# Clearing a stage's semaphores after, instead of before, its last weight refills

## The edit

In SyncE's program, the refills that are issued ahead of a stage's extra loads now stop at the units of the lead instead of three units past it. The clearing of the other pool now follows the refills up to the stage's end plus three units, where it stood ahead of them.

```diff
@@ emit, block.sync
             for st in stages:
                 if st.lead_end is not None:
-                    k.fill(sp, st.lead_end + AHEAD)
+                    k.fill(sp, st.lead_end)
                 if st.loads is not None:
                     st.loads(sp)
-                st.clear(k, sp)
                 if st.end is not None:
                     k.fill(sp, st.end + AHEAD)
+                st.clear(k, sp)
                 if st.stores is not None:
                     st.stores(sp)
```

## What the kernel has to compute

```python
def first_block(x, ...):
    for layer in range(DEPTH):
        h = _rwkv_moba_mixer(x, ...) if layer % 2 == 0 else _dilated_mixer(x, ...)
        x = _layer_norm(DEEPNORM_ALPHA * x + h, ln1_g[layer], ln1_b[layer])
        x = _layer_norm(DEEPNORM_ALPHA * x + _sq_relu_mlp(x, mlp_w1[layer], mlp_w2[layer]),
                        ln2_g[layer], ln2_b[layer])
    return x
...
def second_block(x, ...):
    for l in range(DEPTH):
        h = rmsnorm(x, norm_mix_g[l])
        proj = jnp.einsum('bsd,de->bse', h, w_in[l])
...
        x = x + jnp.einsum('bsd,de->bse', y, w_out[l])
        h = rmsnorm(x, norm_ffn_g[l])
        gu = jnp.einsum('bsd,df->bsf', h, w_ffn_in[l])
        g_ff, u_ff = gu[..., :D_FF], gu[..., D_FF:]
        g_ff = causal_dwconv(g_ff, ffn_conv_w[l], ffn_conv_b[l])
        x = x + jnp.einsum('bsf,fd->bsd', jax.nn.silu(g_ff) * u_ff, w_ffn_out[l])
    return x
```

## The kernel as it stood

| | |
|---|---|
| time, median of 3 runs | 3495.16 us (3493.4 to 3497.01) |
| the profiled execution | 3493.4 us; its span 3491.2 us |
| mean granted TensorE clock | 0.976 |
| TensorE matmuls | 3273.6 us busy, 94% |
| VectorE | 1916.1 us busy, 55% |
| ScalarE | 1185.9 us busy, 34% |
| DMA | 264.81 MB, mean 76 GB/s |
| wait of SyncE in `fill` for `lo_ready` | 3019.5 us in 245 waits |
| chain of waits that ended last | PE 71%, DVE 8%, ACT 3% |

### One profiled run, no edit

How to read it: one execution, slowest core, us unless ns; L and a number is a source line. 1 busy time by engine, 2 the same in 40 slices (tenths; PEclk the granted TensorE clock), 3 DMA queues, 4 the chain that set the end, 5 groups by cost and what they waited for, 6 DMA issues and landing times.

```text
span 3491.2 us, 37068 instructions
## 1 busy us (share of the span) xinstructions
PE 3273.6 (94%) x14704; PEld 2561.2 (73%) x14704; DVE 1916.1 (55%) x2822; ACT 1185.9 (34%) x1849; POOL 198.7 (6%) x173
## 2 busy tenths in 40 slices
PE   9969897999989998899989999999999899999999
PEld 6648785788867776688856758878887667878887
DVE  4673435434367775533357674664556776456463
ACT  4332223423234333423235332342334433243232
POOL 0124220000000001000000000000001000010000
PEclk9989898999999999999999999999999999999999
DMA  4110001222211111222221212222323112222322
GB/s 170 61 49 1 14 3 49 75 94 97 97 68 61 67 67 49 73 92 90 97 93 61 73 48 92 90 97 80 108 81 108 61 61 73 88 94 88 100 92 78
DMA packets 41543, 264.81 MB, mean 76 GB/s; under 512 B 4600, under 2 KB 4984, under 8 KB 13980
## 3 DMA queue, kind: packets, MB, share of 16 engines
q1 hardware_dynamic: 41364, 262.44, 22.0%
q10 hardware_dynamic: 8, 0.01, 0.0%
HBM read 260.33 MB, written 3.42 MB: 76 GB/s over the span
## 4 chain that ended last, share of the span: by engine, by line
PE 71%; DVE 8%; ACT 3%; issue 2%; DVEq 0%; ACTq 0%
PE psum L336 21%; PE psum L337 21%; PE psum L338 21%; DVE w_lo L318 1%; ACT tiles L938 1%; PE psum L917 1%; PE psum L908 1%; PE psum L1893 1%; PE psum L1894 1%; PE psum L1895 1%; PE psum L761 1%; DVE tiles L963 1%; DVE tiles L1697 1%; ACT xT L792 1%; PE psum L1805 1%
## 5 line engine op out<-in xcount | busy, mean ns | idle before, releaser
L336 PE MATMUL psum<-hi,w_hi 128*128 128x512 f32 x3672 | 1475.4, 402 | 47.8 <-DVE lo L773 25.9
L337 PE MATMUL psum<-lo,w_hi 128*128 128x512 f32 x3672 | 1456.0, 397 | 0.0
L338 PE MATMUL psum<-hi,w_lo 128*128 128x512 f32 x3672 | 1455.3, 396 | 0.0
L336 PEld LDWEIGHTS psum<-hi,w_hi 128*128 128x128 f32 x3672 | 692.5, 189 | 230.4 <-issue 43.0
L318 DVE TENSOR_TENSOR w_lo<-ring,w_hi 128x1024 fp32r<-128x1024 f32 (+1 forms) x495 | 604.4, 1221 | 432.1 <-ACT w_hi L310 431.2
L310 ACT ACTIVATE w_hi<-ring 128x1024 fp32r<-128x1024 f32 (+1 forms) x495 | 505.2, 1021 | 944.4 <-PE psum L338 881.1
L337 PEld LDWEIGHTS psum<-lo,w_hi 128*128 128x128 f32 x3672 | 693.0, 189 | 169.4 <-issue 5.6
L338 PEld LDWEIGHTS psum<-hi,w_lo 128*128 128x128 f32 x3672 | 691.8, 188 | 169.4
L726 DVE SCALAR_TENSOR_TENSOR xT<-xT,psum 128x512 f32<-128x512 f32 x96 | 65.9, 686 | 233.3 <-PE psum L338 233.3
L938 ACT ACTIVATE tiles<-tiles,small 128x256 f32<-128x256 f32 (+3 forms) x176 | 95.0, 541 | 165.2 <-DVE small L963 164.5
L1573 DVE TENSOR_TENSOR tiles<-tiles 128x512 f32<-128x512 f32 x64 | 44.4, 693 | 180.5 <-ACT tiles L1565 180.5
(11 more groups left out here) (256 smaller groups left out, 2963.8 us busy)
## 6 DMA issues: line engine op xcount, KB each, us to landing
ring<-in_weights SPq DMA_DIRECT2D x211, 1024.0 KB, 4.8
ring<-in_weights SPq DMA_DIRECT2D x28, 704.0 KB, 4.0
ring<-in_weights SPq DMA_DIRECT2D x4, 896.0 KB, 4.5
held<-in_const SPq DMA_DIRECT2D x2, 1344.0 KB, 10.2
ring<-in_weights SPq DMA_DIRECT2D x3, 832.0 KB, 4.3
xT<-in_x SPq DMA_DIRECT2D x8, 256.0 KB, 6.4
tiles<-bias_repeated SPq DMA_DIRECT2D x8, 256.0 KB, 6.4
out<-xT SPq DMA_DIRECT2D x8, 256.0 KB, 2.8
```

What stands on the lines that cost most here:

```text
L336: pe.matmul(out, hi, rhs.hi(first + at), start=(at == 0), stop=False)
L337: pe.matmul(out, hi, rhs.lo(first + at), start=False, stop=False)
L338: last = pe.matmul(out, lo, rhs.hi(first + at), start=False, stop=(at == total - 1))
```

## A guess before measuring

The prediction took TensorE to bound the kernel where the change acts. It added 29 us of stalls at four boundaries and 10 us of slower clock, 39 us in all, for 3534 us, range 3521 to 3547 us.

## On the chip

Slower: a run takes 1.8% more time than it did.

The changed kernel takes 3558.16 us (3557.18 to 3561.98, four runs) against 3496.09 us before: 62 us more, a ratio of 1.0179 with a 95% interval of 1.0162 to 1.0197. That is slower, as forecast, but 24 us past the 3534 us and outside the range.

The account below looks back on a forecast made before the run.

Parts of the forecast that it names:

- The moved lead refills and loads are worth nothing: The lead's refills and constant loads that move are read much later, so they were forecast to cost nothing.
- The chain at an MLP boundary: relu, high half, low half, refill, clears: Behind stages 4, 5, 6 and 8, TensorE waits for this chain after the last product: together 29 us.
- The clock after each of these stalls: 2.5 us: After each of the four stalls, 6 us of matmuls run at half speed: 2.5 us taken each, 10 us in all.
- Stages 7 and 9 end in a long attention tail: Behind stages 7 and 9, a long attention tail follows the last product, so the moved clears cost nothing there.
- The way to a time that is not slower, stalls that only replace waits already there: TensorE already waits for weights or a split at the boundaries; about 3495 us, chance of within 0.2% 0.02.

## Looking back

### Why the prediction was right in direction and too small

The main cause of the measured loss is that SyncE cleared 56 or 74 semaphores at every one of six stage boundaries while TensorE waited. The clears had been put behind a refill that is released only by a low half made after the stage's last product, and no engine enters the next stage before they are done. TensorE's new waits on the clears are 40.4 us, and its matmuls are busy for 22.9 us more, some 20 us of it at half clock after the stalls: 63.3 us of a span that grew by 65.4 us. With the clears put ahead of the stage's last two refills instead, of which the second is the one that waits for that low half, the kernel took 3497.7 us beside 3494.9 us before; with the clears alone moved, and nothing else of the change, 3561.6 us.

- **The moved lead refills and loads are worth nothing.** Not contradicted. Alone they gave a ratio of 1.0009 (1.0000 to 1.0018), and together with clears ahead of the last two refills 1.0005 (0.9995 to 1.0014). If there is a cost, it is below 0.2%. The trace with them alone shows no new wait, but matmuls busy for 4.5 us more, at a lower granted clock in some stretches of stage 7 (0.92 against 1.00). With the clears alone moved the same stretch was at 0.91. With the lead's refills moved and the clears put ahead of the last two refills it was at 1.00. So the lower clock does not go with the moved refills, and its cause stays open.
- **The chain at an MLP boundary: relu, high half, low half, refill, clears.** Right, in order and in size. The forecast was 7.1, 8.3, 7.1 and 6.7 us of standing still behind stages 4, 5, 6 and 8; the rows say 6.7, 8.2, 7.1 and 6.3 us, 28.2 us in sum against 29. A clear took 0.056 to 0.065 us instead of 0.067. With every semaphore cleared twice the waits rose by 22.7 us for 390 clears, which shows that the clears are in series with TensorE.
- **The clock after each of these stalls: 2.5 us.** Right in size. After the stalls behind stages 4, 5, 6 and 8 the granted clock was at half, 1.2 GHz, for 3.6, 5.6, 5.8 and 5.3 us of the next matmuls, which loses about 10 us in all, as forecast. The kernel with late clears at only these four lost 40.4 us: 28.2 us in waits, 9.3 us in matmuls busy for longer, and about 3 us that no row names. With longer stalls (clears doubled) busy time grew by 1.9 us in all: the loss comes once per stall. The Trainium skill, in "TensorE: Matmul & The Clock Gate", section "HAM oscillation — how this bites in real kernels", describes the same pattern, a matmul clock that falls in each gap and has to be won back each time. The trace agrees: behind stage 4 the granted clock was 0.50 after the restart and 0.98 a few microseconds later.
- **"Stages 7 and 9 end in a long attention tail", so nothing is lost there: this step was wrong**, and it is the whole miss of 24 us. Attention follows the projections closely, and the tail behind the last product of stage 7 is 2.3 us long in the kernel before (its first matmul at 2011.1 us, the next stage's first matmul at 2013.4 us). The last low half is made at the end of it, SyncE then clears 74 semaphores, and TensorE stood still for 6.3 us behind stage 7 and 5.9 us behind stage 9. The restart there is also dearer: the clock stayed at half for 9.4 us behind stage 7 and for at least 12.4 us behind stage 9, and the next stage's first chain of work took 4.5 and 6.0 us longer. These two stages begin with turns and retention instead of dense products; that this is why the clock stays low for longer is not shown. With late clears at these two stages alone the kernel lost 24.1 us (3518.0 against 3493.9 us); with late clears at all the others alone 40.4 us, near the 39 us forecast for them. The forecast had no row of the trace for this step; the two matmul times above, which contradict it, are in the trace of the kernel before.
- **The way to a time that is not slower, stalls that only replace waits already there.** It didn't happen: before the change TensorE had no wait at these six boundaries, and the 40.4 us are all new.

### What to carry to other kernels

A queue that only issues DMAs and clears semaphores is off the critical path until someone waits for its last entry. When such entries are reordered, list for each one what releases it and who waits for it, and check it at every boundary in the trace, not at one kind of boundary. Bookkeeping that gates the next stage belongs ahead of any wait for work that the stage's own end releases; here clears ahead of a stage's last two refills instead of behind them were worth about 60 us (3497.7 against 3558.2 us).

### What the runs showed that I had not expected

- How long the clock stays at half after a stall varies, at the six restarts of one trace, from 3.6 us to over 12 us. With back-to-back 128x512 matmuls behind it, it was 3.6, 5.6, 5.8 and 5.3 us; with turns and retention, 9.4 and at least 12.4 us, after stalls of much the same length (6.3 to 8.2 us and 6.3 and 5.9 us). So it goes with the work that follows, but no run changed that work alone. It hardly went with the stall's length: with stalls of 63.1 instead of 40.4 us in all, busy time was 1.9 us higher.
- A semaphore clear of SyncE is 0.03 us of work and as much again of issue, 0.056 to 0.065 us from start to start; 74 of them took 4.1 to 4.6 us, and TensorE stood still for all of it.
